# Earlier release of a weight slot, and other banks and another place for the rope products, in the last layer of a transformer kernel

## The diff under test

The five rope products get the banks 4, 5, 0, 1, 2 in place of 4, 5, 4, 5, 4. VectorE makes the low part of the projection's seventh slot after its four multiplications of the rope products of the queries, and not before them; the fifth product (of the key) is still multiplied after the ninth slot's low part. The slot of the key/value weights is released at the first score product of the attention, and not at the first transpose behind the attention.

```diff
         for j in range(5):
-            plan(("mrot", j), 4 + j % 2)
+            plan(("mrot", j), (4, 5, 0, 1, 2)[j])
...
                         ins = mm(b[e][:, a : a + w], q_of(l, h)[:, qb * P : (qb + 1) * P], k_of(l, h)[:, 0:w], True, not ext)
+                        if l == 2 and i + a + e == 0:
+                            release(ins)
...
                 low_in2(5)
-                low_in2(6)
                 dve.wait_ge(S("trig_ready"), 2)
...
                          ("mrot", j))
+                low_in2(6)
                 link(dve.tensor_tensor(QM[r, :, :], QM[r, :, :], COSM[r, :].unsqueeze(1).broadcast_to([32, 8, T]), ALU.mult))
```

## The computation

```python
def second_block(...):
    h = rmsnorm(x, g_mix[i])
    u = h @ w_in[i]                       # recurrent columns, MLA columns, gate columns
    gates = jax.nn.sigmoid(u[..., RW_COLS + MLA_COLS:]).reshape(B, T, N_BRANCHES, D)
    y_rw = rwkv7_time_mix(u_rw, ...)
    y_mla = mla_mix(u_mla, ...)
    merged = gates[:, :, 0] * (y_rw @ w_br_rwkv[i]) + gates[:, :, 1] * (y_mla @ w_br_mla[i])
...
def mla_mix(u, positions, g_qa, w_qup, g_kva, w_kvup):
    q = (rmsnorm(cq, g_qa) @ w_qup).reshape(B, T, H, MLA_QK_DIM)
    kv = (rmsnorm(ckv, g_kva) @ w_kvup).reshape(B, T, H, MLA_NOPE_DIM + MLA_V_DIM)
    q_rope = apply_rope_2(q[..., MLA_NOPE_DIM:], cos[:, :, None], sin[:, :, None])
    k_rope = apply_rope_2(kr, cos, sin)
    qh = jnp.concatenate([q[..., :MLA_NOPE_DIM], q_rope], axis=-1)
    ...
    o = bidir_attention(qh, kh, kv[..., MLA_NOPE_DIM:])
```

## Where the time went without the edit

| | before |
|---|---|
| time, median of 3 runs | 2289.1 us (2287.02 to 2296.77) |
| the profiled execution's own time / its span | 2297.99 / 2296.2 us |
| granted TensorE clock, mean over the span | 0.955 |
| PE busy | 2030.1 us (88%) |
| DVE busy | 1274.1 us (55%) |
| ACT busy | 805.8 us (35%) |
| POOL busy | 655.2 us (29%) |
| share of the chain that ended last: PE / POOL / DMA / DVE | 66 / 14 / 6 / 5% |

### Its profile

How to read it: one execution, slowest core, us unless ns; L and a number is a source line. 1 busy time by engine, 2 the same in 40 slices (tenths; PEclk the granted TensorE clock), 3 DMA queues, 4 the chain that set the end, 5 groups by cost and what they waited for, 6 DMA issues and landing times.

```text
span 2296.2 us, 35217 instructions
## 1 busy us (share of the span) xinstructions
PE 2030.1 (88%) x14096; PEld 1641.8 (72%) x14096; DVE 1274.1 (55%) x2330; ACT 805.8 (35%) x1336; POOL 655.2 (29%) x671
## 2 busy tenths in 40 slices
PE   7999989999999999999988999986778677668867
PEld 7999969999999988999877887872333333224425
DVE  5555635655564664654565443285666566666543
ACT  5434335444443454433663323121211222112222
POOL 0000010000000100000002322047777777777772
PEclk9999989999999999999999998998899988989998
DMA  9553506554654524654305000579999999999993
GB/s 307 195 182 118 184 1 220 181 185 146 203 172 157 174 66 136 195 188 128 126 1 178 26 21 27 181 261 369 360 397 372 361 364 367 357 369 368 363 378 145
DMA packets 254878, 489.60 MB, mean 213 GB/s; under 512 B 13936, under 2 KB 174224, under 8 KB 254624
## 3 DMA queue, kind: packets, MB, share of 16 engines
q0 software_dynamic: 73888, 268.53, 31.1%
q1 hardware_dynamic: 177104, 214.32, 28.8%
q10 hardware_dynamic: 3760, 5.02, 0.7%
HBM read 486.74 MB, written 1.05 MB: 212 GB/s over the span
## 4 chain that ended last, share of the span: by engine, by line
PE 66%; POOL 14%; DMA 6%; issue 6%; DVE 5%; ACT 3%; POOLq 0%; DVEq 0%; ACTq 0%
PE bank L763 65%; POOL arena_sb L2720 11%; POOL con_sb L2720 3%; DMA arena_sb<-peer_u,arena_sb 2%; DMA con_sb<-peer_v,arena_sb 2%; DMA arena_sb<-peer_v,arena_sb 1%; DVE parts_sb L2033 0%; PE bank L914 0%; DVE xT_sb L2097 0%; DVE parts_sb L2028 0%; DVE sq_sb L2592 0%; DVE arena_sb L2439 0%; ACT parts_sb L1558 0%; DMA xT_sb<-xT 0%; DMA ring_sb<-ffn_w_gate 0%
## 5 line engine op out<-in xcount | busy, mean ns | idle before, releaser
L763 PE MATMUL bank<-arena_sb 64*64 64x64 f32 (+7 forms) x3688 | 516.3, 324 | 156.1 <-ACT arena_sb L1984 112.6
L763 PE MATMUL bank<-xh_sb,parts_sb 128*128 128x256 f32 x3328 | 605.2, 284 | 19.6 <-DVE parts_sb L2028 16.2
L763 PEld LDWEIGHTS bank<-arena_sb 64*64 64x64 f32 (+4 forms) x3688 | 301.7, 162 | 362.2 <-issue 219.4
L763 PEld LDWEIGHTS bank<-xh_sb,parts_sb 128*128 128x128 f32 x3328 | 514.5, 190 | 25.9 <-issue 25.0
L763 PE MATMUL bank<-xl_sb,parts_sb 128*128 128x256 f32 x1808 | 509.7, 282 | 0.0
L2592 DVE CUSTOM_DVE_ANT_0 sq_sb<-arena_sb 128x1024 f32<-128x1024 f32 x256 | 309.6, 1224 | 265.8 <-DMA arena_sb<-peer_u,arena_sb 262.8
L2028 DVE TENSOR_TENSOR parts_sb<-ring_sb,parts_sb 128x2048 fp32r<-128x2048 f32 x132 | 298.7, 2290 | 174.6 <-ACT parts_sb L1544 174.6
L763 PEld LDWEIGHTS bank<-xl_sb,parts_sb 128*128 128x128 f32 x1808 | 343.5, 190 | 0.0
L2720 POOL DMA_INDIRECT arena_sb<-peer_u,arena_sb x256 | 278.0, 1086 | 196.8 <-DVE arena_sb L2540 113.0
L1544 ACT ACTIVATE parts_sb<-ring_sb 128x2048 fp32r<-128x2048 f32 x132 | 248.0, 1909 | 59.6 <-PE bank L763 58.3
L763 PE MATMUL bank<-h_high_sb,parts_sb 128*128 128x256 f32 x1408 | 255.8, 282 | 0.0
(11 more groups left out here) (273 smaller groups left out, 1871.2 us busy)
## 6 DMA issues: line engine op xcount, KB each, us to landing
ring_sb<-ffn_w_gate SPq DMA_DIRECT2D x44, 1024.0 KB, 5.4
ring_sb<-ffn_w_up SPq DMA_DIRECT2D x44, 1024.0 KB, 6.7
ring_sb<-ffn_w_down SPq DMA_DIRECT2D x44, 1024.0 KB, 5.0
ring_sb<-w_in SPq DMA_DIRECT2D x17, 1024.0 KB, 6.0
ring_sb<-w_in_ab SPq DMA_DIRECT2D x12, 1024.0 KB, 5.2
ring_sb<-w_out SPq DMA_DIRECT2D x12, 1024.0 KB, 5.2
ring_sb<-w_in_cd SPq DMA_DIRECT2D x12, 1024.0 KB, 5.3
ring_sb<-peer_w_q SPq DMA_DIRECT2D x8, 1024.0 KB, 5.3
```

The costliest lines, as they stand in the source:

```text
L763: return pe.matmul(dst, lhsT, rhs, start=start, stop=stop_, skip_group_check=loose)
```

## Forecast, written ahead of the run

TensorE was taken to bound this stretch, both changed places being its pauses. Savings of 6.0 + 1.4 + 4.6 + 2.2 = 14.2 us, less 0.5 us for bank 2, gave 2275.5 us, range 2268 to 2284 us.

## Measured

The edit hardly moved the run time (-0.35%).

| | before | after |
|---|---|---|
| time, median of 20 runs each | 2295.22 us (2282.86 to 2302.14) | 2283.86 us (2276.53 to 2299.8) |
| ratio after / before, 95% interval | | 0.9965 (0.9949 to 0.998) |
| the profiled execution's own time / its span | 2297.99 / 2296.2 us | 2282.65 / 2280.9 us |
| granted TensorE clock, mean over the span | 0.955 | 0.955 |
| PE busy | 2030.1 us | 2029.3 us |

The kernel is faster by 0.35%. Of 2295.22 us that is 8.0 us, with an interval of 4.6 to 11.7 us. The two medians themselves lie 11.4 us apart, which is inside that interval too. Single executions of one kernel lie up to 23 us apart, so the 15.3 us between the two spans isn't the effect; stretches of the traces measure it better.

The account below looks back on a forecast made before the run.

Parts of the forecast that it names:

- the clock behind the rope products: Behind the rope products: 17 matmuls at 0.20 us each, against 0.12 at full clock; if it stays up, 1.4 us saved.
- the wait at the gates: At the gate products: TensorE's wait of 4.59 us for weights goes, as their load is done long before; 4.6 us saved.
- the clock at the gates: Behind the gates' wait: 11 matmuls at 0.42 us each would take 0.22 like the other 85; 2.2 us saved.
- The rope products would run without a pause: At the rope products: no 3.94 us wait for a bank, last ten matmuls 2.4 us, not 4.47; 6.0 us saved.
- The fifth rope product's bank would cost 0.5 us: Bank 2, emptied only behind the ninth slot's low part, is needed by the mixer's first small products; 0.5 us lost.

## Afterwards

### Why the prediction was right in its places and wrong in its size

The main cause of the measured outcome is one pause taken off TensorE's path and one partly taken off. With five banks in place of two for the rope products the stretch from them to the end of the attention fell from 68.2 or 68.3 us, in the three traces without them, to between 61.8 and 62.0 us, in the five traces with them. With the key/value slot released earlier, the stretch of the gate products fell from 30.9 to 27.8 us (three traces) or 26.2 us (one). That makes 9.4 to 11.1 us in the two stretches; the times give 0.35%, 8.0 us (4.6 to 11.7 us). With the banks and VectorE's new order alone the times gave the same 0.35% (0.17 to 0.53%), and with the release alone 0.08% (-0.16 to 0.32%). So the gain from the banks is shown in the stretch and in the times, that from the release in its stretch only.

I had forecast 13.7 us less, to 2275.5 us (the sum gives 2275.4). Of the 8.4 us between this and the measured 2283.86 us, 6.1 us are the base: I started from a median of three runs, 2289.1 us, where twenty runs gave 2295.22 us. The measured time lies just inside the upper end of the range, 2284 us. The chance of 0.62 for more than 0.5% stood on the sum, of which three terms are wrong below: the clock behind the rope products, the wait at the gates and the clock at the gates.

- *The rope products would run without a pause, 6.0 us.* Right: from the first one to the product behind them it took 10.2 us before (1147.59 to 1157.83) and 4.1 us after (1145.36 to 1149.46), 6.1 us less. Of that, the last ten of the 18 matmuls had taken 4.47 us at a low clock and now ran at the pace of the first eight. The order of VectorE's work, which I left in the sum without a price, adds nothing to the banks: with the old order and the five banks the stretch took 61.86 us.
- *The clock would stay up behind them, 1.4 us.* Wrong. TensorE was busy throughout, on 18 matmuls of 32 rows, and the clock still fell to 0.50, its level of 1.2 GHz, from 1149.5 to 1152.5 us; before, it had been 0.50 from 1157.8 to 1161.2 us. So behind the products it was low for about as long as before, with or without a pause. From the end of the rope products to the first small products of the recurrent mixer it took 19.0 us before (1157.83 to 1176.85) and 18.8 us after (1149.46 to 1168.30): 0.2 us.
- *The fifth rope product's bank would cost 0.5 us.* It cost nothing that the stretch shows: VectorE was done with that product at 1168.15 us, just ahead of the first small product of the mixer (1168.30 us), those products followed the chunk before them directly, and the stretch from them to the transposes took 38.9 us in both.
- *The wait of 4.6 us for the gate weights would go.* The load's wait went, but in three of the four traces with two banks for the gates this is the step that failed most. I asked only what ended that wait, not what would end the next one. ScalarE empties the gate products behind six exponentials, four scalings and four copies, and gets there about 10 us behind the first transpose; with two banks the third gate product can't start sooner. Before, the late load had hidden that: ScalarE was through with all of that work and waited 1.99 us for the first gate product (the line below the list). The new wait was 0.7 us in one trace and 2.4 us in three. With six banks for the gates it was gone and the stretch took 25.2 us in one trace, 1.0 to 2.7 us less than with two: so much of the missing gain lay there.
- *The clock would stay up at the gates, 2.2 us.* Mostly wrong. It fell either before the new wait (0.59 over 4 us) or behind it (0.51 over 3.5 us), and also with six banks, where the transposes took 1.9 us in place of 1.0. Wait and clock together I had put at 6.8 us; 3.1 us came, once 4.7 us.

```profile
1227.64 0.38 ACT L1823 ACTIVATE arena_sb<-bank 128x256 f32<-128x256 f32 x1 [1.99 <-PE bank L763]
```

This is ScalarE's timeline in the kernel before, where it empties the first gate product.

Added up, the local terms came to 6.1 + 0.2 + 0.0 + 3.1 (or 4.7) = 9.4 (or 11.0) us, against the 13.7 us of the forecast. What sets the low clock in these two places stays open; the runs show only that taking away the pauses did not take it away.

Was some of it lost later? The first two traces suggest it: the first trace of the kernel before crossed the recurrence in 173.7 us, that of the changed kernel in 180.7 us. The windows over the 124 matmuls (64 rows) that precede the fourth wave's gates show a good part of it, first before, then after:

```profile
1366.32:1379.21 12.89, 12.89 (x124) 10.18 (x125) 4.76 (x13) 2.02 (x8) 0.91 (x2) 1.00 0.00 1
```

```profile
1354.25:1371.34 17.09, 17.09 (x124) 12.91 (x124) 4.76 (x13) 2.01 (x8) 0.90 (x2) 0.70 0.00 1
```

They are the same matmuls, at a clock of 1.00 and of 0.70. But the kernel before, run again unchanged, took 182.6 us for the whole recurrence. Its first trace had been the lucky one. With the release the stretch took 176.3 to 184.4 us in five traces, without it 173.7 to 182.6 us in three; a loss of a few microseconds that the earlier release causes is neither shown nor excluded. The gathers further on, GpSimd's loads of single expert rows, vary more still: from the first to the last it was 744.3 and 732.1 us in the two traces before, 736.1 and 732.9 us in the two after.

The Trainium skill, page "TensorE: Matmul & The Clock Gate", Part 1, says that the same kernel shows a different number of slow matmuls from run to run, by the phase that the clock's activity monitor happens to have when the kernel starts. The traces agree that it varies from run to run: 173.66 and 182.61 us for the same stretch of the same code. That the phase is the reason no run here shows.

The Trainium skill, page "PSUM — Partial Sum Buffer", section "Engine vs sequencer instructions", calls ScalarE's queue strictly first in, first out. A second trace of the changed kernel agrees: both gate products were finished when their 32 matmuls ended at 1215.17 us (1208.10 + 7.07), and ScalarE began to empty the first at 1217.01 us, behind the 15 instructions that stand ahead of it in its program and that it ran without a gap from 1208.56 us on.

### What to carry to other kernels

When a wait for a load is to go, look for what stands right behind it: read each of the other engines' programs up to the next thing that TensorE needs, since the late load may have hidden a second wait. When several small products wait for their evictions, more banks can free TensorE at once, and reordering the evictions may then add nothing. Don't count a low clock as won back because the pause ahead of it goes: behind the rope products it stayed without a pause. Measure a change of a few microseconds by the stretches that it touches, and repeat them; here the rope stretch repeated within 0.2 us and the gate stretch within 1.7 us, while whole executions lay 23 us apart.

### What the runs showed of the hardware that was not expected

Behind 18 matmuls of 32 rows (4.17 us, no pause) the clock was 0.50 for 3 us, from 1149.5 to 1152.5 us, in the first trace of the changed kernel. In the trace with the banks and VectorE's order changed and the release as before it was 0.50 as well, from 1151.9 to 1154.9 us, behind the same 18 matmuls (4.09 us). In the recurrence, with its many 64-row matmuls, the same code ran at a mean clock of 0.94 and of 0.89 in two executions, for 9 us.
